# Two-layer hybrid decoder: layer norm spread over tiles, two retention output banks, scores one chunk ahead, query/key and value tiles alternating

## The edit

In the retention section that follows a convolution section, layer norm blocks 0 to 8 are placed on nine chosen tiles of the head and blocks 9 to 13 between the parts of the output projection. The retention output alternates between banks 5 and 7, and the turned output moves from bank 7 to bank 3; turned input rows take a projection bank in most retention sections. The scores of chunk r+1 come right behind the output of chunk r. From the second group on, each step of head pairs 1 and 2 makes one query/key tile and one value tile of the next pair, so that both weight blocks are in use together; the first group keeps its order. In the convolution section the first residual stands ahead of the first convolution, there are three buffers in place of two for the cast and squared blocks, and the sums run one block later. Some weight casts by DMA and the store of the convolution taps have another place.

```diff
--- before.py
+++ after.py
@@ -28,6 +28,7 @@
 SCALE = 128.0 ** -0.5
 GROW = 2080
 NWS = 3
+LN_TILES = (3, 5, 7, 8, 9, 10, 11, 13, 15)
 OUT_ROWS = (12, 13, 14, 15, 0, 1, 2, 3, 4, 5, 6, 7, 8, 9, 10, 11)
 
 
@@ -163,22 +164,28 @@
     else:
         k = before[1]
         e.ln_stats(k)
-        first, each = (3, 1) if n == 16 else (2, 2)
-        j = 0
-        for i in range(n):
-            tile(i)
-            if i == first:
-                e.ln_std(k)
-            if i >= first:
-                for _ in range(each):
+        if n == 16:
+            j = 0
+            for i in range(n):
+                tile(i)
+                if i == 3:
+                    e.ln_std(k)
+                if i in LN_TILES:
                     e.ln_block(k, j)
                     j += 1
-        while j < 14:
-            e.ln_block(k, j)
-            j += 1
-
-
-def out_proj(e, before, tile):
+        else:
+            for i in range(n):
+                tile(i)
+                if i == 2:
+                    e.ln_std(k)
+                if i >= 2:
+                    e.ln_block(k, 2 * i - 4)
+                    e.ln_block(k, 2 * i - 3)
+            e.ln_block(k, 12)
+            e.ln_block(k, 13)
+
+
+def out_proj(e, before, last, tile):
 
     if before is None:
         for j in range(4):
@@ -192,10 +199,22 @@
     e.residual_load(L, k, 0)
     e.residual_load(L, k, 1)
     e.residual_load(L, k, 2)
+    rest = iter(range(len(LN_TILES), 14) if L == 1 and k < last else ())
+
+    def norm_block():
+        j = next(rest, None)
+        if j is not None:
+            e.ln_block(k, j)
+
+    norm_block()
     e.out_half(L, k, 0, 0)
+    norm_block()
+    norm_block()
     if L == 1:
         tile(0)
+        norm_block()
         tile(1)
+        norm_block()
     e.out_half(L, k, 0, 1)
     e.out_scale(L, k, 0)
     for i in range(2 * L, 4):
@@ -215,7 +234,7 @@
 
     head_tiles(e, before, first, 16)
     e.ret_keys(16 * k)
-    out_proj(e, before, lambda j: e.feature(0, k, j))
+    out_proj(e, before, k, lambda j: e.feature(0, k, j))
     gates = iter(range(4, 20))
 
     def gate():
@@ -226,7 +245,8 @@
     for s in range(16):
         hp, c = s // 4, s % 4
         r = 16 * k + s
-        e.ret_scores(r)
+        if s == 0:
+            e.ret_scores(r)
         if s < 15:
             e.ret_keys(r + 1)
         if 4 <= s < 12:
@@ -238,7 +258,9 @@
                 e.residual_load(before[0], before[1], 3)
             e.residual(before[0], before[1], s)
         if hp in (1, 2):
-            if c < 2:
+            if k:
+                e.qk(k, hp + 1, c)
+            elif c < 2:
                 e.qk(k, hp + 1, 2 * c)
             else:
                 e.value(k, hp + 1, 2 * c - 4)
@@ -248,6 +270,7 @@
             e.ret_out(r)
             if s:
                 e.ret_turn(r - 1)
+            e.ret_scores(r + 1)
         if 4 <= s < 12:
             e.mem_exp(0, k, s - 4)
             if s % 2:
@@ -255,7 +278,9 @@
         if after is not None and 10 <= s < 14:
             e.norm_square(after[0], after[1], s - 10)
         if hp in (1, 2):
-            if c < 2:
+            if k:
+                e.value(k, hp + 1, c)
+            elif c < 2:
                 e.qk(k, hp + 1, 2 * c + 1)
             else:
                 e.value(k, hp + 1, 2 * c - 3)
@@ -298,7 +323,7 @@
             e.glu_store(k, 3)
             e.glu_load(k, 2)
 
-    out_proj(e, before, second)
+    out_proj(e, before, 0, second)
     gates = iter(range(4, 20))
 
     def gate(n):
@@ -314,11 +339,13 @@
             e.mem_exp(1, k, 2 * cb)
         if cb:
             e.conv_cast(k, cb - 1)
+        if cb == 0 and before is not None:
+            e.residual(before[0], before[1], 0)
         e.conv(k, cb)
         if cb == 0:
             e.mem_scores(1, k, 0)
             e.mem_exp(1, k, 0)
-        if before is not None and cb < 4:
+        if before is not None and 1 <= cb < 4:
             if cb == 1:
                 e.residual_load(before[0], before[1], 3)
             e.residual(before[0], before[1], cb)
@@ -330,8 +357,8 @@
             e.glu_load(k, cb + 3)
         if cb < 4:
             e.mem_scores(1, k, 2 * cb + 1)
-        if cb:
-            e.ln_sum(k, cb - 1)
+        if cb >= 2:
+            e.ln_sum(k, cb - 2)
         if after is not None and 5 <= cb < 9:
             e.norm_load(after[0], after[1], cb - 5)
         if cb < 8:
@@ -356,6 +383,7 @@
             e.rope(after[1])
         if after is not None and 7 <= cb < 11:
             e.norm_turn(after[0], after[1], cb - 7)
+    e.ln_sum(k, 10)
     e.conv_cast(k, 11)
     if after is not None:
         e.mem_values(1, k)
@@ -498,8 +526,8 @@
         t1b = [g32[:, 1024 * i:1024 * i + 512] for i in range(2)]
         t2b = [g32[:, 1024 * i + 512:1024 * i + 1024] for i in range(2)]
         CWb = [sb(f"CW{i}", [128, 4, 8, 32], BF16) for i in range(3)]
-        ybb = [sb(f"yb{i}", [128, T], BF16) for i in range(2)]
-        ysqb = [sb(f"ysq{i}", [128, T], BF16) for i in range(2)]
+        ybb = [sb(f"yb{i}", [128, T], BF16) for i in range(3)]
+        ysqb = [sb(f"ysq{i}", [128, T], BF16) for i in range(3)]
         zb = [sb(f"z{i}", [128, T], F32) for i in range(2)]
         ab = [sb(f"ab{i}", [128, T], BF16) for i in range(2)]
         MEAN = sb("MEAN", [128, T], F32)
@@ -817,7 +845,7 @@
 
                     def norm_turn(self, L, k, c):
                         t.wait_ge(s_hb, N.at("hb", (L, k, c)))
-                        b = 7
+                        b = 7 if (L, k) in ((1, ng), (2, 0)) or L == 0 and k != 1 else tile_bank()
                         fill(("tr", L, k, c), b)
                         turned(b, hb[c % 2], 8).then_inc(s_full[b], 1)
 
@@ -913,12 +941,12 @@
                             fill(("lm", k), 5)
                             fill(("lq", k), 6)
                         t.wait_ge(s_yb, N.at("yb", (k, cb)))
-                        t.matmul(bank(5), lhsT=ones[:], rhs=ybb[cb % 2][:], start=(cb == 0), stop=(cb == 11)
+                        t.matmul(bank(5), lhsT=ones[:], rhs=ybb[cb % 3][:], start=(cb == 0), stop=(cb == 11)
                                  ).then_inc(s_full[5] if cb == 11 else s_ls, 1)
                         if cb < 11:
                             N.up("ls", (k, cb, 0))
                         t.wait_ge(*empty(("cv", k, cb)))
-                        t.matmul(bank(6), lhsT=ones[:], rhs=ysqb[cb % 2][:], start=(cb == 0), stop=(cb == 11)
+                        t.matmul(bank(6), lhsT=ones[:], rhs=ysqb[cb % 3][:], start=(cb == 0), stop=(cb == 11)
                                  ).then_inc(s_full[6] if cb == 11 else s_ls, 1)
                         if cb < 11:
                             N.up("ls", (k, cb, 1))
@@ -974,15 +1002,15 @@
                         t.wait_ge(*empty(("v", k, hp, c)))
                         if not first:
                             t.wait_ge(s_stbf, N.at("stbf", r - 1 if c else r - 13))
-                        fill(("o", r), 5)
+                        fill(("o", r), 5 + r % 2 * 2)
                         for h in range(2):
-                            o = bank(5)[:, h * DV:(h + 1) * DV]
+                            o = bank(5 + r % 2 * 2)[:, h * DV:(h + 1) * DV]
                             ins = t.matmul(o, lhsT=ST[r % 2][:, h, :], rhs=v[:, c, h * DV:(h + 1) * DV],
                                            start=True, stop=first)
                             if not first:
                                 ins = t.matmul(o, lhsT=q[:, h, :], rhs=state_bf[:, 2 * hp + h, :],
                                                start=False, stop=True)
-                        ins.then_inc(s_full[5], 1)
+                        ins.then_inc(s_full[5 + r % 2 * 2], 1)
                         fill(("d", r), 6)
                         for h in range(2):
                             ins = t.matmul(bank(6)[:, h * DV:(h + 1) * DV],
@@ -992,8 +1020,8 @@
 
                     def ret_turn(self, r):
                         t.wait_ge(*empty(("o", r)))
-                        fill(("tn", r), 7)
-                        turned(7, ON[r % 2], 3).then_inc(s_full[7], 1)
+                        fill(("tn", r), 3)
+                        turned(3, ON[r % 2], 3).then_inc(s_full[3], 1)
 
                     def out_half(self, L, k, nb, h):
                         w = ("out", L, k, nb, h)
@@ -1124,11 +1152,11 @@
 
                     def conv_cast(self, k, cb):
                         v.wait_ge(s_conv, N.at("conv", (k, cb)))
-                        if cb >= 2:
-                            v.wait_ge(s_ls, N.at("ls", (k, cb - 2, 0)))
+                        if cb >= 3:
+                            v.wait_ge(s_ls, N.at("ls", (k, cb - 3, 0)))
                         elif k:
                             v.wait_ge(*full(("lm", k - 1)))
-                        v.tensor_copy(out=ybb[cb % 2][:], in_=convT[:, cb, :]).then_inc(s_yb, 1)
+                        v.tensor_copy(out=ybb[cb % 3][:], in_=convT[:, cb, :]).then_inc(s_yb, 1)
```

(30 more changed lines are left out.)

## The program it belongs to

```python
for i in range(DEPTH):                      # DEPTH = 2
    h = rmsnorm(x, norm_pre_g[i])
    # i == 0: retention on q, k (8 heads x 128, rotary), v (8 x 192), chunks of 128,
    #         per head (o - mean) * rsqrt(var + EPS)
    # i == 1: u * sigmoid(g) -> causal conv of width 31 -> layernorm over 1536 -> silu
    branch, xq, gate = ...
    xa = memory_attention(xq, mem_k, mem_v)  # 4 heads of 128, 256 memory rows
    y = jnp.concatenate([branch, xa], axis=-1) * jax.nn.silu(gate)
    x = x + rmsnorm(y @ w_out, norm_post_g[i])

# one retention chunk
scores = jnp.einsum('bihd,bjhd->bhij', qn, kn) * intra[None]
inner = jnp.einsum('bhij,bjhv->bihv', scores, vn)
cross = jnp.einsum('bihd,bhdv->bihv', qn, state) * xi[None, :, :, None]
new_state = state * chunk_decay[None, :, None, None] + jnp.einsum(
    'bjhd,bjhv->bhdv', kn * zeta[None, :, :, None], vn)
```

## Where the time went without the edit

| quantity | before |
|---|---|
| time, median of three | 2847.37 us (2836.51 to 2848.52) |
| profiled execution's own time | 2839.98 us |
| its span, slowest core | 2838.1 us (cores 2823.7 to 2838.1) |
| TensorE matmuls busy | 2341.8 us (83%) |
| VectorE busy | 1240.2 us (44%) |
| ScalarE busy | 1296.3 us (46%) |
| GpSimd busy | 485.1 us (17%) |
| TensorE waiting for `P` at line 934 | 84.4 us, 42 times |
| TensorE waiting for `ON` at line 980 | 65.1 us, 34 times, longest 23.5 |
| TensorE waiting for `yb` at line 916 | 55.0 us, 22 times |

### Profiler output for the unedited kernel

The page is one execution under the profiler, slowest core; times in us unless marked ns, Lnnn a source line. Parts: engine busy times, 40 slices in busy tenths (PEclk is TensorE's granted clock), DMA queues, the critical chain, the costliest instruction groups (busy, mean ns, idle before and its releaser), DMA issues.

```text
span 2838.1 us, 49450 instructions; the slowest of 8 cores (2823.7 to 2838.1 us)
## 1 busy us (share of the span) xinstructions
PE 2341.8 (83%) x14864; PEld 1124.8 (40%) x14864; DVE 1240.2 (44%) x2970; ACT 1296.3 (46%) x2665; POOL 485.1 (17%) x846
## 2 busy tenths in 40 slices
PE   2778766679988888898998898988988888988885
PEld 1344332234443445343443345433443345433332
DVE  3254351316633267236553267335563256333423
ACT  2464352434553447244453447344463446444442
POOL 2343231102310014002220014001220023100000
PEclk9899887899999999999999999999999999999997
DMA  7995898883456544664447644664537644665753
GB/s 210 281 286 175 224 177 221 240 244 123 158 184 199 178 155 151 202 194 153 166 151 225 187 145 164 198 191 151 179 130 223 198 144 165 190 200 165 219 165 104
DMA packets 205518, 526.11 MB, mean 185 GB/s; under 512 B 24272, under 2 KB 121680, under 8 KB 179408
## 3 DMA queue, kind: packets, MB, share of 16 engines
q1 hardware_dynamic: 195936, 514.73, 58.7%
q0 software_dynamic: 7600, 7.41, 2.2%
q10 hardware_dynamic: 1728, 0.83, 0.1%
HBM read 453.55 MB, written 84.08 MB: 189 GB/s over the span
## 4 chain that ended last, share of the span: by engine, by line
PE 36%; DMA 26%; DVE 10%; issue 10%; SPq 9%; ACT 8%; POOL 2%; ACTq 1%; DVEq 0%; POOLq 0%
PE psum L804 19%; DMA glu_s<-stage 13%; PE psum L1014 11%; SPq L1760 4%; DMA WS<-wo_s 3%; DMA convT<-conv_w_in 3%; DMA X<-x 2%; PE psum L907 2%; DMA convT<-ret_w_in 2%; ACT P L1442 1%; PE psum L810 1%; DVE G L1111 1%; DMA X<-xm_s 1%; DMA convT<-ret_w_out 1%; SPq L1763 1%
## 5 line engine op out<-in xcount | busy, mean ns | idle before, releaser
L804 PE MATMUL psum<-hT,WS 128*128 128x512 bf16 x4128 | 1006.0, 394 | 62.5 <-DVE stage L1122 21.2
L804 PEld LDWEIGHTS psum<-hT,WS 128*128 128x128 bf16 x4128 | 400.5, 101 | 575.6 <-issue 181.7
L804 PE MATMUL psum<-WS,hT 128*128 128x512 bf16 (+1 forms) x2080 | 437.2, 362 | 59.9 <-DVE G L1111 33.1
L1014 PE MATMUL psum<-WS,yT 128*128 128x512 bf16 x2048 | 453.9, 382 | 15.5 <-DMA WS<-wo_s 12.0
L1497 POOL TENSOR_TENSOR small<-small,mhalf 128x1 f32<-128x1 f32 x132 | 77.8, 589 | 1417.8 <-DVE small L1257 941.2
L1014 PEld LDWEIGHTS psum<-WS,yT 128*128 128x128 bf16 x2048 | 200.6, 98 | 262.9 <-issue 28.8
L804 PEld LDWEIGHTS psum<-WS,hT 128*128 128x128 bf16 x2080 | 199.5, 99 | 253.4 <-issue 95.4
L1246 DVE TENSOR_TENSOR convT<-psum,gpost 128x512 f32<-128x512 f32 x128 | 88.5, 692 | 457.9 <-ACT junk L1277 457.1
L1520 POOL TENSOR_TENSOR QK<-G 128x512 bf16<-128x512 f32 x128 | 184.2, 1440 | 401.2 <-DVE G L1111 399.9
L1361 ACT ACTIVATE yT<-psum 128x512 bf16<-128x512 f32 x256 | 153.0, 598 | 178.2 <-PE psum L804 177.8
L1122 DVE SCALAR_TENSOR_TENSOR stage<-z,psum 128x512 bf16<-128x512 f32 x96 | 66.0, 688 | 338.0 <-ACT z L1370 334.4
(11 more groups left out here) (97 smaller groups left out, 2863.8 us busy)
## 6 DMA issues: line engine op xcount, KB each, us to landing
WS<-wo_s SPq DMA_DIRECT2D x60, 1024.0 KB, 5.7
WS<-wfm_s SPq DMA_DIRECT2D x52, 1024.0 KB, 8.4
G<-glu_s SPq DMA_DIRECT2D x384, 135.0 KB, 3.9
WS<-wug_s SPq DMA_DIRECT2D x42, 1024.0 KB, 5.9
X<-x SPq DMA_DIRECT2D x64, 512.0 KB, 7.4
X<-xm_s SPq DMA_DIRECT2D x64, 512.0 KB, 6.7
WS<-wqk_s SPq DMA_DIRECT2D x28, 1024.0 KB, 6.0
CW<-cw_s SPq DMA_DIRECT2D x96, 256.0 KB, 4.6
```

What stands on the lines that cost most here:

```text
L804: ins = t.matmul(out, lhsT=l, rhs=r, start=(i == 0), stop=(i == len(pairs) - 1))
L1014: ins = t.matmul(bank(b), lhsT=yT[:, OUT_ROWS[8 * h + i], h_cols(c)], rhs=w_tile(w)[:, i, :], start=(h == 0 and i == 0), stop=(h == 1 and ...
```

## A guess before measuring

TensorE was taken to bound the kernel, busy 2341.8 of 2838.1 us. The terms 28 + 24 + 60 - 25 - 7 = 80 us gave 2767 us, range 2710 to 2825.

## On the chip

New time over old: 0.9884, so faster.

The changed kernel takes 2814.26 us (median of four) against 2845.9 us measured beside it: a ratio of 0.9884, 95% interval 0.9842 to 0.9926, so 1.2% faster. The forecast was 2767 us. Its range ended at 2825 us and holds the measured time, but the gain is 32 us where 80 were expected.

A forecast was written before the change was run, and what follows sets the result against it.

The forecast's parts named there:

- The bound: Whole kernel: TensorE bounds it, busy 2341.8 of 2838.1 us, the rest waiting on short chains through VectorE and ScalarE.
- Layer norm: Retention head: five of fourteen blocks move under the output projection, winning 4 of 5.9 us a pair, 28 us.
- Retention loop: Retention loop: second output bank and scores one chunk earlier win 3 us a pair, 24 us.
- 25 us for bank 3: Retention loop: next keys wait about 0.2 us for VectorE to empty the turned output, over some 120 chunks.
- a late weight block: Projection tiles: last value block fetched only about one step before use, costing 1 us a pair, 7 us.
- Convolution: Convolution sections: shorter waits for the cast and behind the exponentials win 7.5 us a pair, 60 us.
- The rival: Retention steps: bank 3 and alternating tiles cost 1 us each, 128 us against 112 won, about 2863 us; slower 0.08.

## Looking back

### Why the prediction was wrong

**What set the outcome.** The convolution part of the change. With it alone the kernel ran at 0.9857 of the kernel before (0.9807 to 0.9907), where the whole change ran at 0.9884 (0.9842 to 0.9926). The steady convolution sections went from 108.1 us to 102.1 with it alone and to 101.8 in the changed kernel. Everything else in the change, layer norm, output banks, scores, order of tiles and casts, together added nothing that can be told apart: the stretches between two convolution loops took 215.7 us before and 216.3 after. Of these parts the order of the tiles, the second output bank and the turned input rows were not put back alone. Against the 80 us of the forecast, the term for the layer norm is short by some 21 us and that for the convolution by 20.

**The bound.** It was said that TensorE bounds the kernel and that its waits on short chains are what can be won. The first half stands; what failed was to price a wait by its own length. Three waits that went stood for 150 us on the slowest core before (65.1 for the normalised output, 55.0 for the cast, 29.9 for the masked scores); TensorE's idle time over the whole kernel fell by 50 us (498.2 to 447.8, median core), and its busy time rose by 13. Other waits stood behind those that went.

**Layer norm, 28 us expected (4 us a pair), about 1 us a pair measured.** This step failed: five of the fourteen blocks were to move behind the head's tiles and save what the head had waited. It took VectorE's room under the output projection for free time. But the projection's second half needs all of the layer norm's output. Before, that second half followed the two projection tiles without a wait and its 32 matmuls took 7.07 us; in the changed kernel, on core 3 (timeline: start, duration, operation, idle time before it):

```profile
1330.77 3.62 PE L832 MATMUL psum<-hT,WS 128*128 128x512 bf16 x16
1337.54 8.75 PE L1042 MATMUL psum<-WS,yT 128*128 128x512 bf16 x32 [3.16 <-DVE yT L1187]
1346.13 3.62 PE L832 MATMUL psum<-hT,WS 128*128 128x512 bf16 x16
```

The head gave 4.6 us and the projection took 5.0: 3.2 us of waiting for the last layer norm block, and 1.7 us because these 32 matmuls took 8.75 us in place of 7.07. The granted clock shows why (busy time by stretch; the last three columns are granted clock, DMA share and GB/s; the waited-for matmuls, then matmuls of the same kind further on):

```profile
1337.50:1346.10 8.60, 8.56 (x32) 3.60 (x33) 1.97 (x3) 2.07 (x6) 0.00 (x0) 0.80 0.00 1
1349.60:1356.50 6.90, 6.90 (x34) 3.13 (x33) 0.00 (x0) 0.60 (x1) 0.00 (x0) 1.00 0.79 254
```

Behind the wait the granted clock is 0.80 on average, a mixture of the two levels 1.2 and 2.4 GHz, and 8.6 us at 0.80 lose 1.7 us; 3.5 us later it is 1.00. The Trainium skill, "TensorE: Matmul & The Clock Gate", section "HAM oscillation — how this bites in real kernels", tells of a matmul kernel in which every wait for a DMA lets the clock fall, so that the next matmuls start at the low level. The trace agrees for this wait, with 1.7 us on top of 3.2. Not every wait does it: one of 2.52 us in the head of the same section was followed by 40 matmuls in 8.61 us, in a stretch at a granted clock of 1.00.

```profile
1315.20 8.61 PE L832 MATMUL psum<-WS,hT 128*128 128x384 bf16 x40 [2.52 <-ACT V L1366]
```

With the layer norm put back under the head alone the kernel ran at 0.9886, the same as with it spread, and the stretches took 217.4 us against 216.3 in a kernel measured beside it with the layer norm spread.

**Retention loop, 24 us won against 25 us for bank 3 and 7 us for a late weight block.** That the balance, next to nothing, came out near is luck: the gain did not come and the cost had another cause. The forecast priced one of the two times a step at which bank 3 changes hands, VectorE emptying the turned output before the next keys, and put the other at nothing: ScalarE copying the keys out before the output is turned. Bank 3 first holds the turned keys, and ScalarE copies them only behind the normalising of the output and, in this step, behind a copy of memory attention (`PT`), in its own order (timeline, core 3):

```profile
1403.08 0.91 ACT L1456 ACTIVATE ON<-psum,small 128x192 bf16<-128x192 f32 x2 [0.59 <-POOL small L1594]
...
1403.89 1.02 ACT L1482 ACTIVATE PT<-psum 128x1024 bf16<-128x1024 bf16 x1
...
1404.79 0.60 ACT L1490 ACTIVATE qkT<-psum 128x512 bf16<-128x512 bf16 x1
...
1405.54 0.33 PE L838 MATMUL psum<-ident,ON 128*128 128x128 bf16 x3 [0.93 <-ACT qkT L1490]
```

The output was normalised by 1404.0 us; TensorE could turn it only at 1405.5, when the copy was done. The kernel before had the same order, with no cost, as the output was turned in another bank; in one of its steps the copy ended at 1406.05 us, just ahead of the turn:

```profile
1405.46 0.59 ACT L1462 ACTIVATE qkT<-psum 128x512 bf16<-128x512 bf16 x1
...
1406.20 0.33 PE L810 MATMUL psum<-ident,ON 128*128 128x128 bf16 x3
```

The waits for this copy add up to 65.8 us in 66 places on the slowest core, against 12.6 us in 22 places for VectorE's emptying of the turned output, which had been put at 25. So the waits for the normalised output (65.1 us, one of 23.5 among them) and the masked scores (29.9 us) of the kernel before mostly came back under another name. In one loop on core 3 the waits were, before and after:

```profile
PE psum L980 <- DVE ST L1200: 4.3, 3, 1.7
PE psum L980 <- ACT ON L1428: 4.0, 4, 1.8
```

```profile
PE psum L838 <- ACT qkT L1490: 8.9, 10, 1.9
PE psum L838 <- DVE yT L1266: 1.6, 3, 0.7
```

With the scores back at the start of their own step the kernel ran at 0.9877 and the wait stayed; with the turned output in a projection bank it ran at 1.0056, and the projection tiles waited for their banks. The first of these leaves the wait where it was, and the second costs more than it frees. The late value block, put at 7 us, cost nothing in the steady part: the whole kernel has two waits for such a weight on its slowest core, 8.5 us together, both in the start, and between 660 and 2600 us no core has one.

What was not shown is which engine sets the loop's 92 us. ScalarE is busy 63.8 and VectorE 62.9 of 92.1 us, so neither is full; the loop looks like a chain through VectorE, GpSimd and ScalarE, but that is argued from the order above and not isolated. A copy of the keys ahead of the normalising in ScalarE's order would test it. It wasn't tried.

**Convolution, 60 us expected, 40 measured.** Half of the mechanism was right, and the size was off: 7.5 us a pair were expected, six steady sections gave 6.3 us each and the last 1.9 us. Third buffers and later sums were to remove most of the wait for the cast; that wait (7.9 us in one section) did go. The chain behind the exponentials, of which a good part was to go with the earlier residual, went only from 10.0 to 8.6 us. And a new wait of 6.3 us (3.5 us with this part alone) stands where a projection tile needs a bank that ScalarE has yet to empty (one section, core 3, changed kernel):

```profile
PE psum L962 <- ACT P L1470: 8.6, 4, 4.0
PE psum L832 <- ACT yT L1389: 6.3, 3, 3.5
```

So the very section shown above for core 3 got only 2 us shorter (107.0 to 105.0); the 6.3 us are the mean of six sections, median over the cores. Of them idle time makes 3.6 (18.8 to 15.2) and busy time about 2 (89.0 to 87.1), at a granted clock of 0.957 after 0.935. That fewer gaps brought the higher clock fits, but was not isolated.

**The start, not in the forecast.** Three casts of weights by DMA were left in the second retention section and four moved under the first convolution section. On core 3 the stretch up to that section got shorter (its loop starts at 491.1 us, before 517.1) and the section itself longer (158.4 us, before 130.8), with DMA busy 0.86 of it where it was 0.79 (by stretch, same columns; two of the changed kernel, then the section before):

```profile
320.70:491.10 170.40, 137.86 (x805) 70.93 (x803) 70.54 (x214) 79.92 (x171) 44.99 (x91) 0.92 0.75 211
491.10:649.60 158.50, 98.77 (x715) 41.43 (x714) 37.87 (x90) 57.95 (x109) 17.85 (x22) 0.83 0.86 223
...
517.10:647.90 130.80, 93.37 (x717) 40.53 (x716) 38.52 (x90) 57.51 (x109) 13.93 (x16) 0.90 0.79 237
```

With the casts put back alone, that section took 126.0 us and ended at 625.3 us, against 638.0 us in a kernel measured beside it with the casts moved. So what the second retention section won at the start, where the kernel before had its one long wait of 23.5 us for the normalised output, was in part paid for again in the next section (one profiled execution of each). The forecast was worked out from a steady pair and had no term for this.

**The rival.** A slower kernel through bank 3 and the alternating tiles, 2863 us, by 1 us of waiting for VectorE a step, did not come. A wait at bank 3 did: 65.8 and 12.6 us over 128 chunks, 0.6 us a step, most of it for ScalarE and not VectorE, and it took the place of the loop's waits that went.

### What to carry to other kernels

Before a wait is counted as won, read what the waiting instruction needs next: here the waits for the cast, the scores and the normalised output were gone, and two others, for the keys' copy and for the gate tiles, took most of their place. Work moved to a place where its engine is idle still has the same consumer; the room is up to that consumer's start, not up to the engine's next work. When a wait sits between two uses of a PSUM bank, look at both who fills it and who empties it, in their own queues, before giving the bank a second user.

### What the runs showed of the hardware

One wait of TensorE cost half as much again as its length: 3.16 us idle, and then 32 matmuls in 8.75 us against 7.07 at a granted clock of 1.00; one of 2.52 us in the same section was followed by matmuls at a granted clock of 1.00. And a start with the same work in it differed by some 20 us between two measurements (first convolution reached at 516.5 us by the kernel before and at 495.8 us by the one with the convolution part alone), while the steady stretches between convolutions took 215.7 and 215.4 us.
